# Experts of a mixture in plain fp32 on sub-blocks of 32 rows, in four column strips of TensorE, instead of three fp32r products on blocks of 128 rows

## The chip, the cores and the metric

One core of a Trainium2 chip (trn2). The metric is the device time of one execution in microseconds; times below are of one core, the only one used.

## The reference

A decoder trunk of two layers on 512 tokens of width 1024, everything in float32. Each layer has an input projection, an RG-LRU group and a latent attention group, an output projection, a layer norm, a mixture of 16 experts with two of them for each token, and a second layer norm. Only the mixture matters here:

```python
def moe_ffn(x2, router_w, router_bias, w_exp_gate, w_exp_up, w_exp_down):
...
    def expert_block(args):
        xb, e = args
        hb = jax.nn.silu(xb @ w_exp_gate[e]) * (xb @ w_exp_up[e])
        return hb @ w_exp_down[e]
```

Each expert's weights are two matrices of 1024x512 and one of 512x1024: 6.29 MB. The result of each token is the sum of its two experts' outputs, weighted by the router's gates. On the inputs given, the router sends 29 to 81 tokens to an expert in layer 0 and 38 to 83 in layer 1, 1024 assignments in each layer.

## The kernel before

The engines run hand-written programs that meet by semaphores; nothing reorders them. A layer's mixture goes as follows.

**Rows.** The router's counts are turned into a place for each assignment in a DRAM buffer `xbuf`, in blocks of 128 rows (P), at least one for each expert. POOL scatters the rows of `x` into it by eight indirect DMAs (L1428). For expert 0's first block the rows are picked on PE by a product with a selection matrix (L626) so that it needn't wait for the scatter. Every other block is fetched into the tile `xg` by a DMA on POOL's queue (L1432 the first, L1455 the rest), and its outputs are stored from `yb` to the same place (L1452); both carry 32, 64, 96 or 128 rows, by how many are filled. At the end eight indirect DMAs on POOL gather each token's two rows (L1490).

**Weights.** An expert's raw fp32 weights are 12 chunks of 128x1024 (RING is 12), of which chunks 0 to 3 are gate, 4 to 7 up and 8 to 11 down. SP loads them as six pairs of 1 MB (L321, L324 and L328 are the first ones), each when the raw chunks that it overwrites have been split. The split makes two fp32r halves: ACT writes `hi` (L886), DVE `lo` = raw - `hi` (L1286).

**Products.** `mm3` (L380, L381, L382) adds three fp32r products 128x512: hi x hi, hi x lo, lo x hi. A block has 48 of them for gate and up (banks 0 and 1) and 24 for down (banks 5 and 6). PE's order in a block is: gate and up, eight transposes of the next block's rows (L604, after the wait on xg_in), the down product of the block before, four transposes of this block's hidden rows (L648). So the down product of a block runs behind the gate and up products of the next. ACT and DVE evacuate: silu of bank 0, the product `hb`, both halves of the turned rows and of the turned hidden rows, the output copies (L899, L900).

**Loops.** All engines loop over the 16 experts and, inside, over an expert's blocks (always one on these inputs). What PE waits for in a block is `xbl` (turned rows split), `w_lo` (weights split), `xg_in` (rows landed), `hbd` (hidden rows), `htl` (their turned halves) and `yevd` (output bank free). `w_used` tells ACT that a chunk's halves may be overwritten.

Of the kernel before, what the change touches and what calls it, by code (L numbers as in the profile page):

```python
# [5 lines left out]
F32 = mybir.dt.float32  # L6
# [6 lines left out]
P = 128  # L13
# [28 lines left out]
MAX_BLOCKS = N_EXP - 1 + SEQ * 2 // P  # L42
# [55 lines left out]
def build(nc, a, out):  # L98
    with ExitStack() as ctx:
# [20 lines left out]
        raw_b = at(82, "raw_b", [P, RING - RA, CH])  # L120
        hi_b = at(114, "hi_b", [P, RING - RA, CH], F32R)
        lo_b = at(146, "lo_b", [P, RING - RA, CH], F32R)
# [24 lines left out]
        xg = at(179, "xg", [P, D])  # L147
        xb_hi = at(183, "xb_hi", [P, DT, P], F32R)
        xb_lo = at(187, "xb_lo", [P, DT, P], F32R)
        rwg = at(205, "rwg", [P, DT * N_EXP])  # L150
        choose = at(191, "choose", [P, TT, P])
        ht_hi = at(191, "ht_hi", [P, FT, P], F32R)
        ht_lo = at(193, "ht_lo", [P, FT, P], F32R)
        sg = at(195, "sg", [P, F_EXP])
        hb = at(197, "hb", [P, F_EXP])
        yb = at(199, "yb", [P, D])

        N_BLK = MAX_BLOCKS + 2
        by_exp = at(199, "by_exp", [P, 2, N_BLK, N_EXP])
# [5 lines left out]
        def hi(j):  # L165
            return hi_a[:, j, :] if j < RA else hi_b[:, j - RA, :]

        def lo(j):
            return lo_a[:, j, :] if j < RA else lo_b[:, j - RA, :]

        def raw(j):
            return raw_a[:, j, :] if j < RA else raw_b[:, j - RA, :]
# [19 lines left out]
        def cols(n):  # L192
# [20 lines left out]
        blk0, filled_rows = sel[:, 0:N_BLK], masked[:, 0:N_BLK]  # L213
        brows = cols(N_BLK).bitcast(I32)
# [4 lines left out]

        xbuf = nc.dram_tensor("xbuf", (MAX_BLOCKS + 2, P, D), F32).ap()  # L220
        spare = nc.dram_tensor("spare", (1, P), F32).ap()
        xrows = xbuf.rearrange("b p d -> (b p) d")

# [8 lines left out]
            rwd lbm lbd cntd chain_d mixs_l mixs_m nz lnm lnm_p chosen scd rowsd c4d xal  # L232
            xbt hbt sgs hbd xbh xbh2 xbl htt hth htl yevd allst
# [3 lines left out]
        pair_in = [sem(f"pair_in{i}") for i in range(PAIRS)]  # L237
        w_hi = [sem(f"w_hi{j}") for j in range(RING)]
        w_lo = [sem(f"w_lo{j}") for j in range(RING)]
        w_used = [sem(f"w_used{j}") for j in range(RING)]  # L240
# [7 lines left out]
                   vd=2 * TT, stdd=2 * TT, lnx=2 * TT, lng=2 * TT, lnb=TT + 1, lnp=TT - 1, lnm=TT + 1, rwd=1, lbm=1, lbd=1, cntd=1, lnm_p=TT - 1, x1d=TT, x1e=TT, lg=TT, sgd=TT,  # L248
                   used_d=1, pfx=1, nbd=1, mixs_l=1, mixs_m=1, chosen=1, scd=1, rowsd=1, c4d=1, xal=TT, allst=1, sp_abs=1, sp_exp=1, pad=1)
        RAW_IN = [16 * len(range(RA + i, N_CHUNK, RA)) for i in range(RA)]  # L250

# [32 lines left out]
        with nc.Block() as block:  # L284
            @block.sync
            def _(sp):
# [11 lines left out]
                one, two = sp.alloc_register("sp_one"), sp.alloc_register("sp_two")  # L298
                sp.wait_ge(cst_in, 16)
                for ly in range(DEPTH):  # L300
                    due = layer(ly)
                    sp.dma_start(par[:, :], a["par"][ly]).then_inc(S["par_in"], 16)
                    for n in range(RA, N_CHUNK):
# [3 lines left out]
                        if ly == 0 and n < RA + (MAX_BLOCKS + 3) // 2:  # L307
                            for b in range(2 * (n - RA), min(2 * (n - RA) + 2, MAX_BLOCKS + 2)):
                                sp.dma_start(xbuf[b], cst[:, 0:D]).then_inc(filled, 16)
# [25 lines left out]
                    for t in range(PAIRS):  # L335
                        sp.wait_ge(w_lo[2 * t], N_EXP * ly + 2)
                        sp.wait_ge(w_lo[2 * t + 1], N_EXP * ly + 2)
                        land(1, [t])
                    with sp.Fori(1, N_EXP - 1) as e:
                        sp.reg_add(one, one, 1)  # L340
                        sp.reg_add(two, two, 1)
                        for t in range(PAIRS - 2):
                            sp.wait_ge(w_lo[2 * t], two)
                            sp.wait_ge(w_lo[2 * t + 1], two)
                            land(e + 1, [t])
# [21 lines left out]
            def _(pe):  # L367
# [7 lines left out]
                for ly in range(DEPTH):  # L375
# [248 lines left out]
                    for c in range(DT):  # L624
                        for i in range(TT):
                            m = nc.tensor.matmul(bank[2 + c // 4][:, c % 4 * P:(c % 4 + 1) * P], x[:, i, c * P:(c + 1) * P], choose[:, i, :], start=(i == 0), stop=(i == TT - 1))  # L626
                        if c % 4 == 3:
                            m.then_inc((S["xbt"], S["hbt"])[c // 4], 1)
# [942 lines left out]
```

## Time and profile before

| | us |
|---|---|
| median of 3 runs | 1258.54 (1257.52 to 1261.98) |
| profiled execution | 1260.19 |
| its span | 1258.6 |
| PE busy | 1114.3 (89%) |
| DVE busy | 936.4 (74%) |
| ACT busy | 808.8 (64%) |
| POOL busy | 148.3 (12%) |
| mean granted clock of PE | 0.949 of full |
| moved by DMA | 298.14 MB, mean 237 GB/s |

The span runs from the first to the last instruction; 1.6 us of the profiled execution lie outside it. Busy shares are means over stages of different kinds: the mixture of layer 0 lies between about 284 and 597 us, that of layer 1 between about 908 and 1219 us. A matmul's record is longer than the distance to the next one, since matmuls are pipelined.

### The profile page before, as it was taken

To read this page: it belongs to the slowest core of one execution; us is meant where nothing else is said; L and a number is where in the kernel's file an instruction comes from. 1 tells how busy PE (TensorE), PEld (TensorE's weight loads), DVE (VectorE), ACT (ScalarE), POOL (GpSimd) and SP (SyncE) were. 2 spreads that over 40 slices of the span, in tenths; PEclk is the share of its full clock that TensorE was granted. 3 is DMA by queue.
4 is the path that set the end of the run, shared out by engine and by line. 5 is a ranking of instruction groups with operands and counts; after the bars stand their busy time and mean duration, and the time that the engine had idled before them with its cause. 6 is when DMAs were issued, how large, how long until landed. Compare 5 with 4: busy or idle time off the path is not lost.

```text
span 1258.6 us, 17713 instructions
## 1 busy us (share of the span) xinstructions
PE 1114.3 (89%) x5264; PEld 902.4 (72%) x5265; DVE 936.4 (74%) x1204; ACT 808.8 (64%) x1053; POOL 148.3 (12%) x142
## 2 busy tenths in 40 slices
PE   7999989996999999997189999899979999999940
PEld 6877666885788888886068776668857888888830
DVE  5358475688899999995753674847888999999736
ACT  4334754363899999994232356543639999999721
POOL 0200010002000000000712000110210000000026
PEclk9999999997999999999579999999989999999985
DMA  9942111138999999976412220211599999999643
GB/s 361 357 140 76 46 64 70 67 148 347 357 395 384 406 394 390 392 292 223 182 54 98 76 76 34 67 67 68 205 358 371 401 394 396 398 408 398 254 129 131
DMA packets 55191, 298.14 MB, mean 237 GB/s; under 512 B 6896, under 2 KB 7152, under 8 KB 30064
## 3 DMA queue, kind: packets, MB, share of 16 engines
q1 hardware_dynamic: 44208, 259.36, 53.8%
q0 software_dynamic: 10944, 38.28, 8.5%
q8 instruction: 22, 0.36, 0.1%
q14 instruction: 17, 0.14, 0.0%
HBM read 263.54 MB, written 34.08 MB: 236 GB/s over the span
## 4 chain that ended last, share of the span: by engine, by line
PE 76%; DVE 10%; DMA 4%; ACT 4%; issue 3%; POOL 3%; POOLq 0%; ACTq 0%; SPq 0%; DVEq 0%
PE bank L380 22%; PE bank L382 21%; PE bank L381 21%; PE bank L604 2%; DVE x L1364 2%; POOL xbuf L1428 2%; PE bank L490 1%; DMA raw_a<-we_in 1%; DMA xg<-xbuf 1%; PE bank L566 1%; PE bank L648 1%; DMA yg<-xbuf,small 1%; PE bank L482 1%; PE bank L481 1%; DVE xc L1113 1%
## 5 line engine op out<-in xcount | busy, mean ns | idle before, releaser
L1286 DVE TENSOR_TENSOR lo_b<-raw_b,hi_b 128x1024 fp32r<-128x1024 f32 x240 | 280.3, 1217 | 30.6 <-ACT hi_b L886 30.2
L886 ACT ACTIVATE hi_b<-raw_b 128x1024 fp32r<-128x1024 f32 x240 | 237.6, 1055 | 2.7 <-PE bank L382 2.7
L1286 DVE TENSOR_TENSOR lo_a<-raw_a,hi_a 128x1024 fp32r<-128x1024 f32 x120 | 138.9, 1219 | 8.3 <-ACT hi_a L886 8.1
L696 ACT ACTIVATE hi_a<-raw_a 128x1024 fp32r<-128x1024 f32 (+1 forms) x62 | 61.6, 999 | 112.6 <-PE bank L382 112.6
L886 ACT ACTIVATE hi_a<-raw_a 128x1024 fp32r<-128x1024 f32 x120 | 117.2, 1048 | 0.3
L380 PE MATMUL bank<-hi_a,xb_hi 128*128 128x512 f32 x256 | 105.4, 412 | 9.2 <-DVE xb_lo L1292 4.9
L380 PE MATMUL bank<-xt_hi,hi_a 128*128 128x512 f32 x272 | 108.7, 400 | 3.8 <-DVE xt_lo L976 3.8
L382 PE MATMUL bank<-xt_hi,lo_a 128*128 128x512 f32 x272 | 107.1, 394 | 0.0
L381 PE MATMUL bank<-xt_lo,hi_a 128*128 128x512 f32 x272 | 107.0, 394 | 0.0
L380 PE MATMUL bank<-hi_b,ht_hi 128*128 128x512 f32 x256 | 102.7, 401 | 1.7 <-ACT yb L900 1.7
L382 PE MATMUL bank<-hi_a,xb_lo 128*128 128x512 f32 x256 | 102.0, 398 | 0.0
L381 PE MATMUL bank<-lo_a,xb_hi 128*128 128x512 f32 x256 | 101.7, 397 | 0.0
L382 PE MATMUL bank<-hi_b,ht_lo 128*128 128x512 f32 x256 | 100.1, 391 | 0.0
L381 PE MATMUL bank<-lo_b,ht_hi 128*128 128x512 f32 x256 | 99.7, 389 | 0.0
L382 PE MATMUL bank<-hi_b,xb_lo 128*128 128x512 f32 x256 | 99.7, 389 | 0.0
L380 PE MATMUL bank<-hi_b,xb_hi 128*128 128x512 f32 x256 | 99.6, 389 | 0.0
L381 PE MATMUL bank<-lo_b,xb_hi 128*128 128x512 f32 x256 | 99.6, 389 | 0.0
L991 DVE TENSOR_TENSOR lo_a<-raw_a,hi_a 128x1024 fp32r<-128x1024 f32 (+1 forms) x62 | 71.3, 1152 | 18.2 <-ACT hi_a L696 18.2
L380 PEld LDWEIGHTS bank<-hi_a,xb_hi 128*128 128x128 f32 x256 | 49.5, 194 | 20.2 <-DVE xb_lo L1292 5.7
L380 PEld LDWEIGHTS bank<-xt_hi,hi_a 128*128 128x128 f32 x272 | 52.0, 191 | 15.7 <-DVE lo_a L969 2.9
L380 PE MATMUL bank<-hi_a,n_hi 128*128 128x512 f32 x144 | 60.3, 419 | 1.7 <-ACT v L740 1.7
L381 PEld LDWEIGHTS bank<-xt_lo,hi_a 128*128 128x128 f32 x272 | 52.0, 191 | 11.1 <-issue 0.5
(254 smaller groups left out, 2318.9 us busy)
## 6 DMA issues: line engine op xcount, KB each, us to landing
raw_b<-we_in SPq DMA_DIRECT2D x128, 1024.0 KB, 7.8
raw_a<-we_in SPq DMA_DIRECT2D x64, 1024.0 KB, 8.0
raw_a<-wm_in SPq DMA_DIRECT2D x54, 512.0 KB, 4.3
xbuf<-cst SPq DMA_DIRECT2D x25, 512.0 KB, 7.3
xbuf<-yb POOLq DMA_DIRECT2D x17, 384.0 KB, 7.0
raw_a<-wm_in SPq DMA_DIRECT2D x16, 384.0 KB, 3.0
xg<-xbuf POOLq DMA_DIRECT2D x16, 384.0 KB, 8.3
lnbc<-ln_in SPq DMA_DIRECT2D x4, 1024.0 KB, 7.7
```

The lines of the kernel that those rows point to most:

```text
L380: nc.tensor.matmul(o, wh, mh, start=first, stop=False)
L381: nc.tensor.matmul(o, wh, ml, start=False, stop=False)
L382: return nc.tensor.matmul(o, wl, mh, start=False, stop=last)
L481: nc.tensor.matmul(o[:, 0:w], q[:, h, i * P:w], kn[:, h, 0:w], start=True, stop=False)
L482: nc.tensor.matmul(o[:, 0:w], q[:, HEADS + h, i * P:w], kr[:, 0:w], start=False, stop=False)
L604: m = nc.tensor.transpose(bank[2 + half][:, c % 4 * P:(c % 4 + 1) * P], xg[:, c * P:(c + 1) * P], ident)
L696: nc.scalar.activation(hi(n % RA)[:, 0:w], raw(n % RA)[:, 0:w], ACT.Copy).then_inc(S["a_hi"], 1)
L886: nc.scalar.activation(hi(j), raw(j), ACT.Copy).then_inc(w_hi[j], 1)
L991: nc.vector.tensor_tensor(lo(n % RA)[:, 0:w], raw(n % RA)[:, 0:w], f(hi(n % RA)[:, 0:w]), ALU.subtract).then_inc(S["a_lo"], 1)
L1286: nc.vector.tensor_tensor(lo(j), raw(j), f(hi(j)), ALU.subtract).then_inc(w_lo[j], 1)
L1364: link(nc.vector.scalar_tensor_tensor(out=x[:, i, :], in0=yg[:, 2 * i + k, :], scalar=gate[:, k * TT + i:k * TT + i + 1], in1=x[:, i, :], ...
L1428: pool.indirect_dma_start(out=xrows, out_offset=bass.IndirectOffsetOnAxis(ap=idx[:, c:c + 1], axis=0), in_=x[:, i, :], in_offset=None).the ...
```

## The change

The mixture works on sub-blocks of 32 rows (SUB). `xbuf` holds sub-blocks; each expert has at least one. Weights stay plain fp32: no halves are made, and the space of raw and halves becomes one `ring` of 36 chunks, three experts' raw weights (DEEP is 3). The experts loop is unrolled, and each engine loops over the sub-blocks of an expert, their count read from memory.

PE's products of a sub-block have the turned rows as the stationary side (128x32) and 256 columns of weights as the moving side. The four LANES write to the output partitions 0 to 31, 32 to 63, 64 to 95 and 96 to 127 of one bank: for gate and up lanes 0 and 1 hold up, lanes 2 and 3 gate; for down the four lanes are the four quarters of the output's 1024 columns. A row of `x` lies in the same way in a tile: its four quarters in four groups of 32 partitions. So fetch and store move 128 runs of 256 elements.

ACT issues both: the fetch (L890) behind Silu, after a wait on `xg_in` for the fetch before it, and the store (L900) after waits on `yevd` and on `yst` for the store before it. POOL copies the fetched slot to `xs`, from where PE turns it. The first two sub-blocks are picked on PE. DVE takes over the output's evacuation. Two small transposes on PE tell SP that gate and up chunks (`gu_free`) or down chunks (`dn_free`) of an expert may be overwritten.

```diff
+SUB = 32
+LANES = P // SUB
+WIDE = D // LANES
+DEEP = 3
...
+        ring = at(34, "ring", [P, DEEP * RING, CH])
...
+            return ring[:, (DEEP - 1 - e % DEEP) * RING + j, :]
...
+        def lanes(ap):
+            return ap.rearrange("b r (j c) -> (b j) r c", j=LANES)
...
+                    def load(e, pairs):
+
+                        for t in pairs:
+                            first = (DEEP - 1 - e % DEEP) * RING + 2 * t
+                            sp.dma_start(ring[:, first:first + 2, :], a["we"][ly, e, t].rearrange("p (c n) -> p c n", c=2)).then_inc(pair_in[e % DEEP][t], 16)
+
+                    sp.wait_ge(*due("pv", HEADS))
+                    sp.wait_ge(*due("nrm_l", QT + KT + LT))
+                    load(0, GATE_UP)
+                    load(0, (4, 5))
+                    sp.wait_ge(*due("nrm_l", sum(SQ_GROUPS)))
+                    load(1, (4, 5))
                     sp.wait_ge(*due("a_lo", N_CHUNK))
-                    for t in range(RA // 2):
-                        sp.dma_start(raw_a[:, 2 * t:2 * t + 2, :], a["we"][ly, 0, t].rearrange("p (c n) -> p c n", c=2)).then_inc(pair_in[t], 16)
                     sp.wait_ge(*due("opd", 2 + TT))
-                    for t in range(RA // 2, PAIRS):
-                        sp.dma_start(raw_b[:, 2 * t - RA:2 * t - RA + 2, :], a["we"][ly, 0, t].rearrange("p (c n) -> p c n", c=2)).then_inc(pair_in[t], 16)
-                    def land(e, pairs):
-                        for t in pairs:
-                            dst = raw_a[:, 2 * t:2 * t + 2, :] if 2 * t < RA else raw_b[:, 2 * t - RA:2 * t - RA + 2, :]
-                            sp.dma_start(dst, a["we"][ly, bass.ds(e, 1), t].rearrange("e p n -> (e p) n").rearrange("p (c n) -> p c n", c=2)).then_inc(pair_in[t], 16)
-
-
-
-                    sp.reg_mov(one, N_EXP * ly + 1)
-                    sp.reg_mov(two, N_EXP * ly + 2)
+                    load(1, GATE_UP)
+                    load(2, GATE_UP)
+                    load(2, (4, 5))
...
+                    sp.dma_start(xg[:, 2:3, :], lanes(xbuf[2:3])).then_inc(S["first_in"], 16)
+                    for e in range(DEEP, N_EXP):
+                        sp.wait_ge(*due("gu_free", e - DEEP + 1))
+                        load(e, GATE_UP)
+                        sp.wait_ge(*due("dn_free", e - DEEP + 1))
+                        load(e, (4, 5))
...
+                        for i in range(TT):
+                            for j in range(LANES):
+                                m = nc.tensor.matmul(bank[3][j * SUB:(j + 1) * SUB, 0:WIDE], choose[:, which, i, :], x[:, i, j * WIDE:(j + 1) * WIDE], start=(i == 0), stop=(i == TT - 1))
+                        m.then_inc(S["xrd"], 1)
...
+                    def turn_next():
+                        pe.wait_ge(S["xcp"], gc)
+                        turn_x(xs)
+                        pe.reg_add(gc, gc, 1)
+
+                    def freed(name):
+                        nc.tensor.transpose(bank[7][0:SUB, 0:SUB], ident[0:SUB, 0:SUB], ident[0:SUB, 0:SUB]).then_inc(S[name], 1)
+
+                    def gate_up(e):
+
+                        for k in range(DT):
+                            if k % 4 == 0:
+                                pe.wait_ge(*landed(ly, e, k // 4))
+                                pe.wait_ge(*landed(ly, e, 2 + k // 4))
+                            for j in range(LANES):
+                                c0 = k % 2 * F_EXP + j % 2 * WIDE
+                                m = nc.tensor.matmul(bank[0][j * SUB:(j + 1) * SUB, 0:WIDE], xt[:, k % 2, k // 2, :], chunk(e, 4 * (1 - j // 2) + k // 2)[:, c0:c0 + WIDE], start=(k == 0), stop=(k == DT - 1))
+                        m.then_inc(S["gud"], 1)
...
-                        for j in range(8, RING):
-                            pe.wait_ge(w_lo[j], lapd)
-                            for half in range(2):
-                                m = mm3(bank[5 + half][:, :], ht_hi[:, j - 8, :], ht_lo[:, j - 8, :], hi(j)[:, half * HALF:(half + 1) * HALF], lo(j)[:, half * HALF:(half + 1) * HALF], j == 8, j == RING - 1)
-                            m.then_inc(w_used[j], 1)
+                        pe.wait_ge(S["hth"], gd)
+                        for t in range(FT):
+                            if t % 2 == 0:
+                                pe.wait_ge(*landed(ly, e, 4 + t // 2))
+                            for j in range(LANES):
+                                m = nc.tensor.matmul(bank[5][j * SUB:(j + 1) * SUB, 0:WIDE], ht[:, t % 2, t // 2, :], chunk(e, 8 + t)[:, j * WIDE:(j + 1) * WIDE], start=(t == 0), stop=(t == FT - 1))
+                        m.then_inc(S["yd"], 1)
...
-                            for side in range(2):
-                                for j in range(4 * side, 4 * side + 4):
-                                    pe.wait_ge(w_lo[j], lap)
-                                    for kk in range(2):
-                                        k = 2 * (j % 4) + kk
-                                        m = mm3(bank[side][:, :], xb_hi[:, k, :], xb_lo[:, k, :], hi(j)[:, kk * F_EXP:(kk + 1) * F_EXP], lo(j)[:, kk * F_EXP:(kk + 1) * F_EXP], k == 0, k == DT - 1)
-                                    m.then_inc(w_used[j], 1)
-                            pe.wait_ge(xg_in, turn_goal)
-                            turn_x(0, S["xbt"])
-                            turn_x(1, S["hbt"])
-                            with pe.If(pe.snap(gm, min_val=0, max_val=MAX_BLOCKS) > 0):
-                                down()
+                            if e:
+                                with pe.If(b < 1):
+                                    freed("gu_free")
+                            gate_up(e)
+                            if e == 0:
+                                with pe.If(b < 1):
+                                    pe.wait_ge(*due("chosen1", 1))
+                                    pick_rows(1)
+                                    pe.wait_ge(*due("xgd", 2))
+                                    turn_x(xg[:, 1, :])
+                                with pe.If(b > 0):
+                                    turn_next()
+                            else:
+                                turn_next()
+                            if e:
+                                with pe.If(b < 1):
+                                    down(e - 1)
+                                    freed("dn_free")
+                            with pe.If(b > 0):
+                                down(e)
                             pe.wait_ge(S["hbd"], g)
-                            for c in range(FT):
+                            for c in range(2):
...
+                    def fetch():
+
+                        act.wait_ge(xg_in, x_goal)
+                        act.dma_start(xg[:, bass.ds(act.snap(xslot, min_val=0, max_val=3), 1), :], lanes(xbuf[bass.ds(act.snap(xrow, min_val=0, max_val=MAX_SUBS + 2), 1)])).then_inc(xg_in, 16)
...
+                        act.wait_ge(S["yevd"], gy)
+                        act.wait_ge(yst, y_goal)
+                        act.dma_start(lanes(xbuf[bass.ds(act.snap(yrow, min_val=0, max_val=MAX_SUBS - 1), 1)]), yb[:, bass.ds(act.snap(yslot, min_val=0, max_val=3), 1), :]).then_inc(yst, 16)
...
+                            nc.scalar.activation(sg[0:2 * SUB, :], bank[0][2 * SUB:P, 0:WIDE], ACT.Silu).then_inc(S["sgs"], 1)
+                            if e == 0:
+                                act.wait_ge(scat, 16 * 2 * TT * (ly + 1))
+                            fetch()
+                            if e == 0:
+                                with act.If(b > 0):
+                                    store()
+                            else:
+                                store()
...
+                            nc.vector.tensor_tensor(hb[0:2 * SUB, :], bank[0][0:2 * SUB, 0:WIDE], sg[0:2 * SUB, :], ALU.mult).then_inc(S["hbd"], 1)
...
+                            nc.vector.tensor_copy(xt[:, :, :, :], bank[2][:, 0:WIDE].rearrange("p (k j r) -> p k j r", k=2, r=SUB)).then_inc(S["xbl"], 1)
+                            if e == 0:
+                                with dve.If(b > 0):
+                                    take_y()
+                            else:
+                                take_y()
+                            dve.wait_ge(S["htt"], g)
+                            nc.vector.tensor_copy(ht[:, :, :, :], bank[4][:, 0:2 * P].rearrange("p (c h r) -> p c h r", c=2, r=SUB)[:, :, 0:2, :]).then_inc(S["hth"], 1)
...
+                    def take_rows():
+
+                        pool.wait_ge(*due("first_in", 16))
+                        pool.wait_ge(xg_in, x_goal)
+                        pool.wait_ge(S["xbt"], gt)
+                        nc.gpsimd.tensor_copy(xs[:, :], xg[:, bass.ds(pool.snap(slot, min_val=0, max_val=3), 1), :].rearrange("p o n -> p (o n)")).then_inc(S["xcp"], 1)
```

The order of the instructions shows three places. First PE, the products of one block, before; `w_lo8` is the split of chunk 8, `ht_hi` and `ht_lo` the halves of the turned hidden rows:

```order
L604 MATMUL bank<-cst,xg 128x128 [waits xg_in]
L604 MATMUL bank<-cst,xg 128x128 x7
L644 COMPARE_AND_BRANCH
L380 MATMUL bank<-hi_b,ht_hi 128x512 [waits w_lo8,htl,yevd]
L381 MATMUL bank<-lo_b,ht_hi 128x512
L382 MATMUL bank<-hi_b,ht_lo 128x512
L380 MATMUL bank<-hi_b,ht_hi 128x512
L381 MATMUL bank<-lo_b,ht_hi 128x512
L382 MATMUL bank<-hi_b,ht_lo 128x512
```

And PE at the first sub-block of expert 1 now; `pair_in1_2` is the third pair of the ring's second expert, L615 a small transpose that carries `gu_free`:

```order
L652 COMPARE_AND_BRANCH [waits xbl]
L615 MATMUL bank<-cst 32x32
L652 UNCONDITIONAL_BRANCH
L625 MATMUL bank<-ring,xt 32x256 [waits pair_in1_2,pair_in1_0]
L625 MATMUL bank<-ring,xt 32x256 x15
L625 MATMUL bank<-ring,xt 32x256 [waits pair_in1_3,pair_in1_1]
L625 MATMUL bank<-ring,xt 32x256 x15
L606 MATMUL bank<-cst,xs 128x128 [waits xcp]
L606 MATMUL bank<-cst,xs 128x128
L612 REGISTER_ALU
L666 COMPARE_AND_BRANCH
L636 MATMUL bank<-ring,ht 32x256 [waits pair_in0_4,hth,yevd]
```

A block's 48 gate and up matmuls of 512 columns have become 32 of 256 columns for a sub-block, eight transposes two, and the waits on splits are waits on landed pairs.

Second ACT, the whole loop body of a sub-block now (before, it held the splits, Silu and the copies):

```order
L921 ACTIVATE sg<-bank 64x256 [waits gud]
L890 ISA [waits xg_in]
L890 DMA xg<-xbuf 128x1x256
L891 ISA
L894 REGISTER_ALU
L900 ISA [waits yst,yevd]
L900 DMA xbuf<-yb 4x32x256
```

and POOL's store of a block before:

```order
L1466 ISA [waits yevd]
L1466 TENSOR_LOAD small
L1466 ISA x2
L1440 COMPARE_AND_BRANCH
L1441 COMPARE_AND_BRANCH
L1452 ISA
L1452 DMA xbuf<-yb 128x1024
```

Fetch and store have moved from POOL's queue to ACT's, and each now stands behind a wait on the landing of its predecessor (xg_in, yst).

Third SP, the loads now, from the first of the mixture on:

```order
L331 DMA ring<-we_in 128x2048 [waits nrm_l,pv]
L331 DMA ring<-we_in 128x2048 x5
L331 DMA ring<-we_in 128x2048 [waits nrm_l]
L331 DMA ring<-we_in 128x2048
L331 DMA ring<-we_in 128x2048 [waits opd,a_lo]
L331 DMA ring<-we_in 128x2048 x9
L345 DMA xg<-xbuf 128x1x256 [waits scat]
L331 DMA ring<-we_in 128x2048 [waits gu_free]
L331 DMA ring<-we_in 128x2048 x3
L331 DMA ring<-we_in 128x2048 [waits dn_free]
L331 DMA ring<-we_in 128x2048
```

Before, only six pairs of expert 0 were loaded ahead of the scatter (wait scat); now three experts are, and each later expert waits for gu_free and dn_free.

## Rows read from the trace of the kernel before

**Rows 1.** The page, sections 1 and 2: busy time by engine; granted clock in tenths.
```profile
PE 1114.3 (89%) x5264; PEld 902.4 (72%) x5265; DVE 936.4 (74%) x1204; ACT 808.8 (64%) x1053; POOL 148.3 (12%) x142
...
PEclk9999999997999999999579999999989999999985
```

**Rows 2.** Stretches: us, busy us of each engine, granted clock, DMA share, GB/s.
```profile
300.00:332.00 32.00, 23.66 (x96) 19.04 (x96) 23.39 (x24) 21.81 (x25) 1.06 (x2) 0.78 0.99 379
332.00:550.00 218.00, 217.76 (x1024) 180.79 (x1025) 201.21 (x199) 211.48 (x248) 12.49 (x24) 0.99 1.01 390
...
950.00:1175.00 225.00, 222.37 (x1054) 184.78 (x1053) 208.73 (x206) 220.27 (x258) 13.03 (x25) 1.00 1.01 394
```

**Rows 3.** The page, section 5: groups; busy us, mean ns, idle before.
```profile
L1286 DVE TENSOR_TENSOR lo_b<-raw_b,hi_b 128x1024 fp32r<-128x1024 f32 x240 | 280.3, 1217 | 30.6 <-ACT hi_b L886 30.2
L886 ACT ACTIVATE hi_b<-raw_b 128x1024 fp32r<-128x1024 f32 x240 | 237.6, 1055 | 2.7 <-PE bank L382 2.7
```

**Rows 4.** Timeline of PE in layer 0: start us, us, instruction.
```profile
415.61 1.03 PE L604 MATMUL bank<-cst,xg 128*128 128x128 f32 x8
416.40 0.47 PE L380 MATMUL bank<-hi_b,ht_hi 128*128 128x512 f32 x1
416.71 0.39 PE L381 MATMUL bank<-lo_b,ht_hi 128*128 128x512 f32 x1
416.94 0.40 PE L382 MATMUL bank<-hi_b,ht_lo 128*128 128x512 f32 x1
...
433.34 0.93 PE L604 MATMUL bank<-cst,xg 128*128 128x128 f32 x7
```

**Rows 5.** Timeline of PE, attention of layer 0, and one router product.
```profile
38.19 0.55 PE L407 MATMUL bank<-par,rw 128*16 128x1 f32 x16
...
186.53 0.60 PE L481 MATMUL bank<-kn,q 128*128 128x256 f32 x2
186.96 0.59 PE L482 MATMUL bank<-kr,q 128*128 128x256 f32 x2
...
193.98 1.02 PE L481 MATMUL bank<-kn,q 128*128 128x512 f32 x2
194.84 1.02 PE L482 MATMUL bank<-kr,q 128*128 128x512 f32 x2
```

**Rows 6.** The page, section 3: packets, MB and share of each DMA queue.
```profile
q1 hardware_dynamic: 44208, 259.36, 53.8%
q0 software_dynamic: 10944, 38.28, 8.5%
```

**Rows 7.** DMA issues: count, KB each, median us to landing.
```profile
xg<-xbuf POOLq DMA_DIRECT2D x16, 384.0 KB, 8.3
...
xg<-xbuf POOLq DMA_DIRECT2D x12, 256.0 KB, 7.3
...
out_dram<-x SPq DMA_DIRECT2D x4, 512.0 KB, 2.6
...
xg<-xbuf POOLq DMA_DIRECT2D x2, 512.0 KB, 8.5
...
xg<-xbuf POOLq DMA_DIRECT2D x4, 128.0 KB, 2.4
```

**Rows 8.** Timelines: SP behind the scatter, ACT at the end of each mixture.
```profile
295.37 0.81 SPq L328 DMA_DIRECT2D raw_a<-we_in  x2
...
919.36 0.80 SPq L328 DMA_DIRECT2D raw_a<-we_in  x2
...
591.04 0.59 ACT L900 ACTIVATE yb<-bank 128x512 f32<-128x512 f32 x1
...
1212.04 0.59 ACT L900 ACTIVATE yb<-bank 128x512 f32<-128x512 f32 x1
```

More of the change, by code:

```diff
@@ L236, in build @@
         raw_in = [sem(f"raw_in{i}") for i in range(RA)]
[L237 to L240, printed above, removed]
+        pair_in = [[sem(f"pair_in{r}_{t}") for t in range(PAIRS)] for r in range(DEEP)]
         gath = [sem(f"gath{i}") for i in range(TT)]
@@ L335, in _ @@
[L335 to L345, printed above, removed]
-                        with sp.If(e > 1):
-                            for t in range(PAIRS - 2, PAIRS):
-                                sp.wait_ge(w_lo[2 * t], one)
-                                sp.wait_ge(w_lo[2 * t + 1], one)
-                                land(e, [t])
@@ L367, in _ @@
             def _(pe):
[L368 removed]
+                g, gx, gd, gc = (pe.alloc_register(n) for n in ("pe_g", "pe_gx", "pe_gd", "pe_gc"))
                 pe.reg_mov(g, 1)
@@ L623, in _ @@
                     pe.wait_ge(*due("chosen", 1))
[L624 to L628, printed above, removed]
+                    pick_rows(0)
+                    pe.wait_ge(*due("xgd", 1))
@@ L629, in _ @@
+                    turn_x(xg[:, 0, :])
                     pe.wait_ge(*due("nbd", 1))
-                    with pe.Fori(0, N_EXP) as e:
-                        blocks = pe.value_load(nblk[0:1, bass.ds(e, 1)], min_val=1, max_val=TT)
-                        with pe.Fori(0, blocks):
+                    pe.wait_ge(*due("hbz", 1))
+                    for e in range(N_EXP):
+                        blocks = pe.value_load(nblk[0:1, e:e + 1], min_val=1, max_val=SEQ // SUB)
+                        with pe.Fori(0, blocks) as b:
@@ L868, in _ @@
                     transposed_out(1)
-                    upper_0(range(0, 1))
                     normalise(0, 3)
@@ L938, in _ @@
+                            act.reg_add(g, g, 1)
+                    store()
+                    act.wait_ge(xg_in, x_goal)
+                    act.wait_ge(yst, y_goal)
+                    nc.scalar.activation(lbias[0:N_EXP, :], lbias[0:N_EXP, :], ACT.Copy).then_inc(S["allst"], 1)
                     if ly < DEPTH - 1:
@@ L1295, in _ @@
-                    lower_0(range(0, 2))
-                    lower_x()
-                    lower_0(range(2, 8))
-                    link(nc.vector.tensor_scalar(blk0, iota[:, 0:N_BLK], float(P), None, ALU.mult))
-                    link(tt(cnt, cnt, first[:, 0:N_EXP], ALU.add))
-                    mine, before = by_exp[:, 0], by_exp[:, 1]
-                    ends = cnt.unsqueeze(1).to_broadcast([P, N_BLK, N_EXP])
-                    starts = first[:, 0:N_EXP].unsqueeze(1).to_broadcast([P, N_BLK, N_EXP])
@@ L1305, in _ @@
-                    tt(mine, ends, wide(blk0, N_EXP), ALU.subtract)
-                    link(tt(before, starts, wide(blk0, N_EXP), ALU.is_gt))
-                    link(nc.vector.tensor_scalar(mine, mine, 0.0, float(P), ALU.max, ALU.min))
-                    link(tt(before, before, mine, ALU.mult))
-                    link(tt(mine, mine, before, ALU.subtract))
-                    link(nc.vector.tensor_reduce(filled_rows, mine, AX.X, ALU.add))
-                    nc.vector.tensor_copy(brows, filled_rows).then_inc(S["rowsd"], 1)
+                    for i in range(TT):
+                        m = nc.vector.tensor_scalar(choose[:, 1, i, :], iota[:, SUB:2 * SUB], dstk[:, i:i + 1], None, ALU.is_equal)
@@ L1313, in _ @@
+                    link(m)
+                    for i in range(TT):
+                        m = nc.vector.scalar_tensor_tensor(out=choose[:, 1, i, :], in0=iota[:, SUB:2 * SUB], scalar=dstk[:, TT + i:TT + i + 1], in1=choose[:, 1, i, :], op0=ALU.is_equal, op1=ALU.add)
+                    m.then_inc(S["chosen1"], 1)
                     link(tt(tmp, s_e, oh1, ALU.mult))
@@ new lines, in _ @@
+                    pool.reg_mov(slot, 2)
+                    for e in range(N_EXP):
+                        blocks = pool.value_load(nblk[0:1, e:e + 1], min_val=1, max_val=SEQ // SUB)
+                        with pool.Fori(0, blocks) as b:
+                            if e == 0:
+                                with pool.If(b > 0):
+                                    take_rows()
+                            else:
+                                take_rows()
+                    pool.reg_add(gt, gt, 2)
```

328 lines of the change are left out of this document (107 added, 221 removed).

## The prediction

> **What bounds the kernel now.** I read the page's totals first: PE is busy 89% of the span and its granted clock is near full almost everywhere [rows 1]. Then the table of stretches, since only the MoE stages change. In both MoE stretches PE is busy over 98% of the time, at full clock, and the DMA share is 1.0 at 390 to 394 GB/s [rows 2]: two resources are full at once. DVE and ACT are also near full, mostly with the weight splits, 240 long operations of each in one group alone [rows 3]. The timeline of PE gives the period: the eight transposes of x rows come at 415.61 and again at 433.34 us, so one block of 128 rows, one expert, takes 17.73 us [rows 4]. In that time an expert's six loads arrive, 6.29 MB in all, at 393 GB/s 16.0 us. So DMA stands only 1.7 us behind PE: whatever is taken from PE, an expert's weights cannot arrive faster than 16.0 us.
>
> **What the change does to the amount of work.** Routing of the given inputs, counted from the reference, makes 40 sub-blocks of 32 rows in each layer (2.5 for an expert, every expert 1 to 3), where there were 16 blocks. Weights are still loaded once for an expert.
>
> PE, one sub-block: 32 gate/up matmuls in 8 groups of four strips and 16 down matmuls in 4 groups, each 256 wide, fp32. A plain fp32 matmul 256 wide starts 0.43 us before its successor, one 512 wide 0.86 us [rows 5]; that is a full-array price. If the four strips of a group run side by side, a group costs 0.43 us. Issue doesn't forbid it: 16 matmuls with loads of 16 columns each began within 0.48 us [rows 5], 0.03 us each. So 12 x 0.43 = 5.2. Four transposes 128x128, by the eight at 415.61 (0.79 us to the next matmul, which then takes 0.31 to its successor where 0.23 is usual): 0.109 each [rows 4], 0.44 in all. At each of four switches between dependent pieces the last record lasts 0.16 us longer than matmuls are apart (0.39 against 0.23) [rows 4]: 0.64. Branch, register and the semaphore of the copied tile: no row isolates them; nothing to 0.6, I take 0.3. Sum **6.6 us for a sub-block**, 16.5 for an expert against 17.73.
>
> DVE and ACT lose all splits (360 each) and keep two to four short operations on a sub-block; sg and its product on 64x256 are nearer to 0.3 than to the 0.6 us of ACT's 128x512 copy [rows 8]. PE's turn and the down product of the sub-block before (about 2 us) hide them; without that cover about 1 us more. POOL's copy of the fetched rows (128x256) precedes the turn and is one sub-block ahead. These cost nothing while the rows are there in time.
>
> DMA, one sub-block: a fetch and a store, each 128 pieces of 1 KB, where there were up to 128 pieces of 4 KB for a block. Queue q0 took 8.5% of 16 engines for 10944 packets of 3.5 KB: 156 ns each; q1 245 ns for 5.9 KB [rows 6]. In proportion a 1 KB piece is 43 ns, by the line through both 63; I take 50. 256 x 0.05 / 16 = 0.8 us, so an expert needs 16.0 + 2.5 x 0.8 = 18.0 us, **7.2 for a sub-block**. That is above PE's 6.6; with three experts loaded ahead it binds only partly.
>
> **The term that decides: the fetch.** Before, POOL's own queue fetched a block once in 17.7 us, a landing of 8.3 us was hidden [rows 7]. Now ACT issues one for each sub-block, and its wait on xg_in lets it issue only when the fetch before has landed: one is in flight, although the tile has four slots. The store behind it waits for its own predecessor (yst), and both use ACT's queue. So a sub-block can't take less than one landing. Rows for it: xg fetches beside weight loads took 8.3 us for 96 pieces, 7.3 for 64, 8.5 for 128 [rows 7]. The slope is 1 us for 32 pieces, so 128 pieces are 8.5 to 9.3. The lower end is a transfer with nothing beside it: 128 pieces in 2.6 us [rows 7]. Weights now keep the engines busy 7.2 of each 9 us, so the loaded rows are nearer: 8.9. Landing, semaphore, ACT's registers and issue: 0.3 more. Counting the quiet part at PE's 6.6, 1 = 7.2/9.2 + (P - 7.2)/6.6 gives P = 8.6; against that the store's 128 pieces share the queue, which the old rows don't hold to this extent. I take **P = 9.2 us**, ends 8.3 and 10.2.
>
> **The sum.** In layer 0 the scatter lands at 295.4 (SP's loads behind it start at 295.37 and 919.36 [rows 8]). Sub-blocks 0 and 1 are picked on PE and run before; the third waits for its first fetch, alone on its way 2.4 us by the 128 KB row [rows 7], POOL's copy and turn: 300.0, and 924.0 in layer 1. Then 38 periods and 2.7 for the last down, copy and store's issue. Before, the last copy of outputs ends at 591.6 and 1212.6 [rows 8].
> Layer 0: 300 + 38 x 9.2 + 2.7 = 652.3, that is +60.7. Layer 1: 924 + 349.6 + 2.7 = 1276.3, +63.7. Everything else as it was. 1260.2 + 124.4 = 1384.6 for the profiled execution (span 1258.6 and 1.6 outside); the median of the runs is 1.6 below it. **Forecast 1384 us**; P of 8.3 to 10.2 gives 1315 to 1460.
>
> One page bears directly on this term. The Trainium skill, "DMA: Bandwidth & Descriptors", section "Why a DMA increments its semaphore by 16 and not by 1", says that a transfer goes to as many engines as the largest number up to 16 that divides the slowest dimension of both sides. The DRAM side of these transfers is [4][32][256], the other [128][256]: four engines of 16. No row here shows such a transfer. By that page of the Trainium skill the sum would be that of the third rival.
>
> **Rivals.**
> 1. *Faster: landing is short.* A transfer of 128 KB took 2.4 us, ACT's queue is another than POOL's, and pieces are small. If a fetch lands in under 6.3 us on the mean, PE's 6.6 binds: 300 + 250.8 + 2.7 = 553.5 (-38.1) and 1177.5 (-35.1), **1185**; with DMA's 7.2 instead, 1233. It decides from a period under 7.45. Against: every fetch beside loads took 7 us and more. Chance 0.22.
> 2. *Strips only partly side by side.* 0.545 a group instead of 0.43 makes P = 7.9 if the fetch is hidden: 602.9 and 1226.9, 1284 (1250 to 1330). Nothing in the trace uses strips. Chance 0.05. The Trainium skill, "TensorE: Matmul & The Clock Gate", Part 3, gives three column tiles 2.38 times the rate of one; scaled to four, as an estimate, that is this 0.545.
> 3. *The transfers go through few engines.* If four engines carry the 256 pieces of a sub-block, each spends 64 x 0.05 = 3.2 us on them beside weights: 24.0 us for an expert there, which alone gives no less than 1348. The latency comes on top. 32 pieces on an engine, each behind a weight piece of 8 KB (0.33 by the line through [rows 6], 0.38 together), are 12 us and about 2 more. An expert's 48 weight pieces on an engine last 18.4 us so, in which 1.3 fetches land; the other 1.2 sub-blocks run at 6.6. P = 10.5: 701.7 and 1325.7, **1482** (1348 to 1550). Chance 0.16. It is what that section of the Trainium skill would make of this kernel.
> 4. *The passes of fp32 stand in each other's way.* Every fp32 matmul shows two records [rows 5]. If the second pass of a strip blocks the next strip's start, a group takes 0.94: P = 12.7, about 1650. Chance 0.08.
> 5. *Strips serial*: a group is 4 x 0.43, P = 22, about 2360. Chance 0.04. The change then doesn't do what it says.
>
> **How the numbers follow.** The forecast's case has 0.42; 0.03 is left for none of these. A measurement of this kernel can tell about 0.5% (6 us) from no change: 1252 to 1265. Under it: rival 1 and a little of rival 2: 0.24. Within: 0.04. Over it: forecast, 3, 4, 5 and most of 2: 0.72. The range takes the forecast's own 1315 to 1460, all of rival 3 and nearly all of rival 1: **1180 to 1550**; out of it are 4, 5, the rest and a margin for misjudged ends, 0.2. Most of the chance is on one side of the kernel before; the forecast's own range is 1315 to 1460.
>
> **What would show it.** In the changed profile, MoE stretches should run from about 300 to 652 and from 924 to 1276. ACT's fetch issues (L890) should be 9 us apart, each right behind the landing of the one before; landings of xg about 9 us; PE busy 6.6 of 9.2 us and idle before L606 until POOL's copy (xcp), POOL idle until a DMA; DMA share near 0.8. Right in PE's term: 12 groups in 5.2 us, two records each, four strips overlapping in time. Rival 1: PE busy over 95% there, or DMA share 1.0, and fetch issues tied to L921 instead of a landing. Rival 2: the same with groups of 0.55. Rival 3: landings over 10 us. Rivals 4 and 5: PE never idle and groups of 0.9 or 1.7. I would be wrong beyond all this if PE's idle pieces lowered its granted clock: 1.00 in MoE now, 0.78 in the stretch with the wait of 7 us at the start [rows 2]; at half of it P would be 13.

## The result, and the profile after

The changed kernel takes 1429.07 us (median of 4 runs, 1427.79 to 1433.5) against 1259.62 us: 1.135 times as long, 95% interval 1.132 to 1.139. The forecast was 1384, its own range 1315 to 1460, the whole range 1180 to 1550. The profiled execution has a span of 1431.7 us against 1258.6 (it is the slowest of the four, 1433.5 us).

The page after, sections 1 to 4, to be read beside [rows 1, 6]; q10 is ACT's queue, and the last line gives shares of the chain of work that ended last:

```profile
PE 1105.8 (77%) x10612; PEld 714.1 (50%) x10612; DVE 518.0 (36%) x1007; ACT 300.3 (21%) x503; POOL 139.6 (10%) x154
...
PEclk9999999986898889879579999999878798898795
DMA  9422025857865757753412220257677576676614
...
q1 hardware_dynamic: 42744, 253.33, 45.5%
q10 hardware_dynamic: 21120, 20.97, 4.5%
...
DMA xbuf<-yb 34%; PE bank L625 8%; PE bank L375 6%; PE bank L376 6%; PE bank L377 6%; PE bank L636 4%; DMA xg<-xbuf 3%; DVE x L1333 2%; PE bank L485 1%; DMA xbuf<-x,small 1%; DMA yg<-xbuf,small 1%; PE bank L673 1%; PE bank L477 1%; PE bank L476 1%; POOL xbuf L1393 1%
```

DVE and ACT have lost their splits (518 and 300 us busy, from 936 and 809). PE is as busy as before in a longer span, and DMA is no longer full in the mixtures. The stretches say the same, to be read beside [rows 2]; columns are us, busy us of each engine, granted clock, DMA share, GB/s:

```profile
300.00:676.00 376.00, 280.78 (x3895) 146.19 (x3899) 53.25 (x156) 15.77 (x39) 15.45 (x39) 0.85 0.66 254
...
640.00:676.00 36.00, 35.32 (x566) 19.27 (x569) 8.24 (x24) 1.96 (x6) 2.00 (x5) 1.00 0.37 126
1016.00:1389.00 373.00, 281.00 (x3900) 146.50 (x3900) 53.57 (x157) 14.56 (x39) 15.63 (x39) 0.84 0.65 250
```

In the mixture of layer 0 PE is busy 281 of 376 us, DMA at two thirds. Only at the end, from 640 us, where the experts' last weights have landed and the DMA share falls to 0.37 (some loads for the next layer), does PE have work nearly all the time: 35.32 of 36 us. The table of waits (engine, line, waited for; us, times, longest) says for what the engines wait:

```profile
POOL xs L1401 <- DMA xg<-xbuf: 507.9, 42, 23.2
...
ACT sg L921 <- DMA xbuf<-yb: 366.4, 30, 22.1
ACT sg L921 <- PE bank L625: 277.8, 44, 8.5
```

ACT's Silu ends 366 us of idle time when a *store* lands: the wait on yst stands in front of it in ACT's program. POOL's copy waits 508 us for fetches. The table puts the whole of an idle time down to one landing, though the wait for the fetch before (xg_in) stands in front of Silu too. Added up over ACT's timeline, both layers, ACT stands 172 us between Silu and the fetch's issue, and 212 us in front of the store's issue when its copy on DVE was done and only the store before was missing. In the chain that ended last, the stores' landings have 34% and the fetches' 3%. One such place on ACT's timeline (start us, us, what; in brackets the idle time before and its end):

```profile
369.43 0.38 ACT L921 ACTIVATE sg<-bank 64x256 f32<-64x256 f32 x1 [9.92 <-DMA xbuf<-yb]
375.09 0.59 ACTq L890 DMA_DIRECT2D xg<-xbuf  x1
376.32 0.61 ACTq L900 DMA_DIRECT2D xbuf<-yb  x1
378.14 0.38 ACT L921 ACTIVATE sg<-bank 64x256 f32<-64x256 f32 x1 [8.33 <-DMA xbuf<-yb]
391.21 1.07 ACTq L890 DMA_DIRECT2D xg<-xbuf  x1
395.06 0.62 ACTq L900 DMA_DIRECT2D xbuf<-yb  x1
396.11 0.38 ACT L921 ACTIVATE sg<-bank 64x256 f32<-64x256 f32 x1 [17.59 <-DMA xg<-xbuf]
```

Of the 8.33 us in front of the Silu at 378.14, ACT spent the first 5.3 waiting for a fetch, although the line names the store. The fetch issued at 375.09 is followed by the next one only at 391.21, when it has landed: 16.1 us. The store of 376.32 holds the one of 395.06 in the same way: 18.7 us. The same stretch on PE:

```profile
379.96 3.66 PE L625 MATMUL bank<-ring,xt 128*32 128x256 f32 x64 [0.43 <-issue]
391.69 0.69 PE L606 MATMUL bank<-cst,xs 128*128 128x128 f32 x2 [8.07 <-POOL xs L1401]
392.31 3.22 PE L636 MATMUL bank<-ring,ht 128*32 128x256 f32 x32
```

PE waits 8.07 us for the rows, and then the down product takes 3.22 us where it takes 1.93 elsewhere (next fence): the granted clock had fallen to the half level (1.2 GHz) in the wait, as two short stretches show (columns as above):

```profile
384.00:388.00 4.00, 0.00 (x0) 0.00 (x0) 0.00 (x0) 0.00 (x0) 0.00 (x0) 1.00 1.01 370
...
391.00:394.00 3.00, 2.31 (x18) 1.09 (x22) 0.00 (x0) 0.00 (x0) 0.40 (x1) 0.50 0.25 98
```

Where fetches are in time, the same loop looks like this:

```profile
403.25 0.44 PE L606 MATMUL bank<-cst,xs 128*128 128x128 f32 x2
...
403.62 1.93 PE L636 MATMUL bank<-ring,ht 128*32 128x256 f32 x32
...
405.49 0.44 PE L673 MATMUL bank<-cst,hb 128*128 128x128 f32 x2
...
405.99 3.66 PE L625 MATMUL bank<-ring,xt 128*32 128x256 f32 x64
...
409.58 0.44 PE L606 MATMUL bank<-cst,xs 128*128 128x128 f32 x2
```

A sub-block takes 6.33 us there (403.25 to 409.58). The 32 gate and up products take 3.59 us to the next instruction; alone they would take 32 x 0.43 = 13.8 by [rows 5]. So the four strips run side by side, 3.8 times as fast.

**The sum against the trace.** POOL's first copy is at 299.83 us. The last output copies end at 677.0 and 1389.4 us, so layer 0's mixture ends 85.4 us later than before (forecast 60.7). The period is (677.0 - 300 - 2.7) / 38 = 9.85 us, forecast 9.2. The mixture of layer 1 adds 83.9 from its own scatter on (forecast 63.7), and its scatter lands 7.5 us later after layer 0's end than before, which the forecast had at nothing: about 3 us until the gather's results, 3 between, 1.6 in the scatter, now beside ten pairs of weights (10 MB) loaded ahead. The three parts are 176.8 us; the span grew by 173.1, since what follows the last output copy of layer 1 is 3.7 us shorter (42.3 us, before 46.0).

### The profile page after: what moved, and what is told of

It reads as the page before. It is cut to its first block, busy times and chain, and to the rows that moved or that the text cites. A ratio compares the mean times of both kernels' runs of the same rounds, so it can differ in the third digit from the quotient of the medians.

```text
span 1431.7 us, 27133 instructions
## 1 busy us (share of the span) xinstructions
PE 1105.8 (77%) x10612; PEld 714.1 (50%) x10612; DVE 518.0 (36%) x1007; ACT 300.3 (21%) x503; POOL 139.6 (10%) x154
## 4 chain that ended last, share of the span: by engine, by line
DMA 40%; PE 37%; issue 10%; DVE 8%; ACT 2%; POOL 1%; ACTq 1%; POOLq 0%; DVEq 0%; SPq 0%
DMA xbuf<-yb 34%; PE bank L625 8%; PE bank L375 6%; PE bank L376 6%; PE bank L377 6%; PE bank L636 4%; DMA xg<-xbuf 3%; DVE x L1333 2%; PE bank L485 1%; DMA xbuf<-x,small 1%; DMA yg<-xbuf,small 1%; PE bank L673 1%; PE bank L477 1%; PE bank L476 1%; POOL xbuf L1393 1%
## 5 line engine op out<-in xcount | busy, mean ns | idle before, releaser
L625 PE MATMUL bank<-ring,xt 128*32 128x256 f32 x5120 | 337.5, 422 | 6.3 <-issue 4.7
L1303 DVE TENSOR_TENSOR hb<-bank,sg 64x256 f32<-64x256 f32 x80 | 33.3, 417 | 607.9 <-ACT sg L921 607.9
L625 PEld LDWEIGHTS bank<-ring,xt 128*32 128x32 f32 x5120 | 181.8, 121 | 136.9 <-issue 56.3
L636 PE MATMUL bank<-ring,ht 128*32 128x256 f32 x2560 | 170.9, 412 | 0.8 <-DVE yb L1290 0.7
L673 PE MATMUL bank<-cst,hb 128*128 128x128 f32 x160 | 40.6, 341 | 120.7 <-DVE hb L1303 120.4
L636 PEld LDWEIGHTS bank<-ring,ht 128*32 128x32 f32 x2560 | 80.5, 117 | 65.8 <-issue 29.8
L606 PE MATMUL bank<-cst,xs 128*128 128x128 f32 x156 | 36.8, 321 | 72.0 <-POOL xs L1401 72.0
L377 PEld LDWEIGHTS bank<-xt_hi,lo_a 128*128 128x128 f32 x272 | 51.8, 190 | 11.0
L377 PE MATMUL bank<-hi_a,n_lo 128*128 128x512 f32 x144 | 56.7, 394 | 0.0
L376 PE MATMUL bank<-lo_a,n_hi 128*128 128x512 f32 x144 | 56.6, 393 | 0.0
## 6 DMA issues: line engine op xcount, KB each, us to landing
ring<-we_in SPq DMA_DIRECT2D x192, 1024.0 KB, 10.5
```

The source lines that it names most:

```text
L376: nc.tensor.matmul(o, wh, ml, start=False, stop=False)
L377: return nc.tensor.matmul(o, wl, mh, start=False, stop=last)
L606: m = nc.tensor.transpose(bank[2][:, c * P:(c + 1) * P], rows[:, c * P:(c + 1) * P], ident)
L625: m = nc.tensor.matmul(bank[0][j * SUB:(j + 1) * SUB, 0:WIDE], xt[:, k % 2, k // 2, :], chunk(e, 4 * (1 - j // 2) + k // 2)[:, c0:c0 + WID ...
L636: m = nc.tensor.matmul(bank[5][j * SUB:(j + 1) * SUB, 0:WIDE], ht[:, t % 2, t // 2, :], chunk(e, 8 + t)[:, j * WIDE:(j + 1) * WIDE], start ...
L673: m = nc.tensor.transpose(bank[4][:, c * P:(c + 1) * P], hb[:, c * P:(c + 1) * P], ident)
```

## The experiments

In all of them the period of a sub-block is what is asked for. Four theories were on record: A, a transfer with a slowest dimension of 4 is carried by four of the 16 DMA engines; B, a transfer of 128 pieces takes 9 us beside loads whatever its form; C, gaps between the runs are slow; D, one transfer in flight makes the period.

**e1_fetch_rows.** The tile holds a row as four neighbouring partitions, so that a fetch is 128 runs one behind the other; DVE's copy puts them in order.

```diff
-                        act.dma_start(xg[:, bass.ds(act.snap(xslot, min_val=0, max_val=3), 1), :], lanes(xbuf[
+                        act.dma_start(xg[:, bass.ds(act.snap(xslot, min_val=0, max_val=3), 1), :].rearrange("p o c -> p (o c)"), by_row(xbuf[
...
+            return ap.rearrange("b r (j c) -> (b r j) c", j=LANES)
```

> Theory A: fetch and store each go through only four of the 16 DMA engines, because the slowest dimension of their DRAM side is 4; each of the 32 pieces of a transfer on such an engine stands behind a piece of weights, so the transfers take 10 to 20 us while weights are loaded. Here the fetch alone is turned so that its 128 pieces lie one behind the other in DRAM and its slowest dimension is 128. By A fetches land in about 5 us even beside weights, the store still takes some 12, the period of a sub-block falls from 9.8 to about 8.3 us and the time to about 1315 us. Theory B (as in the forecast): a transfer of 128 pieces beside weight loads takes 9 us whichever way its dimensions lie, and the chain of single transfers makes the period: the time stays near 1429. Theory C: the pieces are slow because runs of 1 KB are read with gaps of 4 KB; then it gains here as by A.

1383.03 us (1.100 of before, 1.096 to 1.105). A fetch now has a median of 2.1 us:

```profile
q10 hardware_dynamic: 22080, 20.98, 4.8%
...
xg<-xbuf ACTq DMA_DIRECT2D x80, 128.0 KB, 2.1
```

ACT now stands only 20 us in front of the fetch's issue, but 269 in front of the store's (212 before this edit). The gain is 46 us where A had 114: the fetch is as short as A says, the size is missed, since the store behind it in ACT's program is as slow as ever.

**e2_store_lanes.** The store as four DMAs of one lane each, the fetch as it was.

```diff
+                        for j in range(LANES):
+                            act.dma_start(xbuf[bass.ds(row, 1), :, j * WIDE:(j + 1) * WIDE].rearrange("b r c -> (b r) c"), yb[j * SUB:(j + 1) * SUB, bass.ds(place, 1), :].rearrange("p o c -> p (o c)")).then_inc(yst, 16)
```

> The store alone is cut into four DMAs, one for each lane of 32 partitions, whose slowest dimension is 32; the pieces and their addresses in DRAM stay as they are, with gaps. ACT issues three more DMAs of 0.6 us in each sub-block. A: stores land in about 6 us, the fetch still takes some 12; about 1315 us. B: no gain, rather some us more for the issues, 1429 to 1450. C: no gain either, since the gaps stay. So this one tells A from C.

1414.02 us (1.122, 1.117 to 1.127): 15 us faster, nearer to B's and C's figures than to A's. The wait has moved here too: ACT stands 79 us for the stores' landing and 229 for the fetches' (172 in the changed kernel). Alone it settles nothing.

**e3_both.** Both edits.

> Both edits. A: no landing is waited for any longer; PE's 6.3 us or the DMA engines' 7.2 us a sub-block bind: 1175 to 1235 us, below the kernel before (1259). B: 1384 to 1440.

1269.89 us (1.0085, 1.005 to 1.012). B and C fall: the store's edit, which changes neither a piece nor a gap, is worth 113 us beside e1 where it was worth 15 alone. Each transfer that was left slow held ACT by itself, as the waits of e1 and e2 show. A's figure of 1235 at most is missed by 35 us. A piece of the timeline and the DMA issues (median us to landing) say why:

```profile
401.51 0.38 ACTq L893 DMA_DIRECT2D xg<-xbuf  x1
...
402.17 0.41 DVE L1295 COPY yb<-bank 128x256 f32 x1
...
407.32 1.86 ACTq L905 DMA_DIRECT2D xbuf<-yb  x4
409.75 0.38 ACT L926 ACTIVATE sg<-bank 64x256 f32<-64x256 f32 x1 [8.36 <-DMA xg<-xbuf]
```

```profile
q10 hardware_dynamic: 26880, 21.00, 5.3%
...
xg<-xbuf ACTq DMA_DIRECT2D x80, 128.0 KB, 7.3
xbuf<-yb ACTq DMA_DIRECT2D x320, 32.0 KB, 5.2
```

The fetch goes out 0.1 us behind the Silu before it, but the store waits 4.7 us after its copy on DVE is done, until the store before has landed; then its four issues take 1.9 us. Silu's line names the fetch (27 of its waits, 212 us, do), but ACT stood only 20 us in front of fetches and 161 in front of stores whose copy was done. With a single store in flight, a landing beside weights is still waited for, though 16 engines carry it: here theory D is at work.

**e4_no_loads.** The changed kernel, SP's loads of experts 3 to 15 left out.

```diff
                         sp.wait_ge(*due("gu_free", e - DEEP + 1))
-                        load(e, GATE_UP)
                         sp.wait_ge(*due("dn_free", e - DEEP + 1))
-                        load(e, (4, 5))
```

> The kernel as changed, but the weights of experts 3 to 15 are not loaded; each uses those of one of the first three (outputs are others, and so is the routing of layer 1: only layer 0 is to be read). If the landings are long because pieces stand behind weight pieces on the same engines, then without them a transfer takes 3 to 4 us, PE is never idle in layer 0's mixture, a sub-block takes 6.3 us and the mixture ends at about 545 us instead of 676. If the transfers are slow by themselves (B without the loads' part), the period stays over 8 us.

1167.6 us (one run; its outputs are others, so only layer 0 counts); layer 0's last output copy is at 545.95 us, where A expected about 545 and the changed kernel has 676.6, and PE is busy 32.00 of 32 and 168.00 of 168 us (stretches, columns as above):

```profile
300.00:332.00 32.00, 32.00 (x489) 16.88 (x491) 6.55 (x19) 2.81 (x5) 2.01 (x5) 0.95 0.13 41
332.00:500.00 168.00, 168.00 (x2689) 90.23 (x2685) 37.12 (x108) 10.30 (x27) 10.86 (x27) 1.00 0.14 43
```

With one transfer in flight and its form unchanged, PE is never idle in these stretches once no weights travel. So it is beside the weights that the landings become long.

**e5_two_flying.** Two fetches and two stores may be on their way; form unchanged.

```diff
-                        act.wait_ge(xg_in, x_goal)
+                        for i in range(2):
+                            with act.If(act.snap(x_par, min_val=0, max_val=1) < 1 if i == 0 else act.snap(x_par, min_val=0, max_val=1) > 0):
+                                act.wait_ge(xg_in[i], x_goal[i])
```

> The changed kernel with its transfers as they are (slowest dimension 4), but two fetches and two stores may be on their way: one semaphore for the even and one for the odd ones, on ACT, DVE and POOL. Theory A (four engines carry them): those engines themselves are full; 64 pieces of a sub-block at 0.05 us and their share of weights, 19 pieces at 0.31 us, are 9.1 us, and a second transfer only stands behind the first in the same queue: 1350 to 1420 us. Theory D, my forecast's own term (one transfer in flight makes the period): it gains nearly all, about 1235 us.

1381.03 us (1.0955, 1.092 to 1.099): as A says, far from D's 1235. Now PE waits 175 us (30 times) for POOL's copy, which waits for a fetch; in the changed kernel it waited 120 us for hb, which stands behind Silu, and 72 for the copy. With the form unchanged, a second transfer in flight is worth 48 of the 170 us.

**e6_both_two_flying.** e3's forms and e5's semaphores.

> Both transfers over 16 engines (as in e3_both) and two of each in flight. In e3_both ACT still waits 27 times for a fetch and 14 times for a store in its loop; a loaded fetch takes 7.3 us there. If that wait is what holds e3_both at 1270, the period falls from about 7.5 us to what the DMA engines need, 7.2 us, or to PE's 6.3 where they are ahead: 1215 to 1240 us. If the DMA engines bind already (their share is 0.89 in the middle of the mixture), it stays within 1255 to 1275.

1180.44 us, 0.938 of the kernel before (0.936 to 0.940): faster than both kernels, and than expected. The stretches:

```profile
332.00:500.00 168.00, 165.17 (x2640) 89.99 (x2636) 38.78 (x106) 9.91 (x26) 10.47 (x26) 1.00 1.02 418
...
920.00:1145.00 225.00, 215.77 (x3431) 119.30 (x3423) 52.68 (x141) 13.61 (x36) 13.48 (x34) 1.00 0.91 368
```

PE is busy 98% at full clock and DMA is full in layer 0, at 418 GB/s against 390 from 332 to 550 us in [rows 2]. A fetch takes 10.2 us here, longer than in e3, and nobody on ACT waits for it: Silu's 75 waits are for PE, and ACT stands 15 us in front of fetches and 2 in front of stores whose copy was done.

The four times make a square (us). A second flight is worth 48 us in the first row and 89 in the second:

| | one in flight | two in flight |
|---|---|---|
| slowest dimension 4 | 1429.1 | 1381.0 |
| both over 16 engines | 1269.9 | 1180.4 |

**e7_lane_outer.** Gate and up with the lane as the outer loop.

```diff
-                        for k in range(DT):
...
-                            for j in range(LANES):
+                        for j in range(LANES):
+                            for k in range(DT):
```

> The changed kernel, with gate_up's loops exchanged: all eight products of one lane, then the next lane, so that successive matmuls use the same strip. If strips run side by side only when successive matmuls address different ones, the 32 matmuls take 32 x 0.43 = 13.8 us instead of 3.5, a sub-block 16.6 us, the whole about 1960 us. If PE reorders or overlaps them anyway, 1429.

1778.03 us, one run, under the 1960 expected. On PE's timeline the 32 products take 11.50 us:

```profile
409.43 11.50 PE L624 MATMUL bank<-ring,xt 128*32 128x256 f32 x64
420.86 0.44 PE L606 MATMUL bank<-cst,xs 128*128 128x128 f32 x2
```

So strips overlap when successive matmuls address different ones; in this order they gain little: 11.43 us to the next instruction, 0.36 us a product, against 0.11 in the interleaved one. That it is 0.36 and not 0.43 wasn't expected and stays open.

**e8_store_halves.** The store as two DMAs of two lanes each: slowest dimension 2.

```diff
+                        for h in range(2):
+                            act.dma_start(xbuf[bass.ds(row, 1), :, 2 * h * WIDE:(2 * h + 2) * WIDE].rearrange("b r (j c) -> (b j) r c", j=2), yb[2 * h * SUB:(2 * h + 2) * SUB, bass.ds(place, 1), :]).then_inc(yst, 16)
```

> The changed kernel, its store cut in two DMAs of two lanes each, so that the slowest dimension is 2 (in e2_store_lanes four DMAs with 32, in the changed kernel one with 4). Pieces, addresses and their number are the same. If the number of engines goes by that dimension, each half is carried by two engines: ACT's queue then shows 132 packets for a fetch (128 and 4) and 2 x (64 + 2) for a store, the same sum, and if both halves go to the same two, each of these has 64 store pieces and 32 of the fetch in a sub-block beside its weights: 14.9 us of weight pieces and 2.5 x 96 x 0.046 = 11 us of small ones for an expert, 3.7 us more than on four engines, so the time rises by 100 us or more, to 1520 to 1650. If only the number of pieces or of DMAs matters, 1420 to 1440.

1552.43 us, one run: 123 us slower than the changed kernel, as the number of engines predicts, while four DMAs of dimension 32 made it faster. For the store, then, neither more DMAs nor the gaps are the cause; the dimension is. For the fetch no run separates the dimension from the gaps, since e1 changes both. The queue's count of packets is the sign of the engines:

```profile
q10 hardware_dynamic: 21120, 20.97, 4.2%
```

The sum fits 80 x (132 + 2 x 66). In each kernel the packets of ACT's queue over its 80 sub-blocks are the 256 pieces and one more for each engine of each transfer: 264 with dimensions 4 and 4 (4 + 4 more), 276 in e1 (16 + 4), 324 in e2 (4 + 4 x 16), 336 in e3 (16 + 64). With 16 engines for the halves e8 would have 292. The trace's own records of this queue agree: 20480 packets of 1 KB in each of the five, and 640, 1600, 5440, 6400 and, in e8, 640 of 4 bytes. At one time at most 7 packets of it are under way in the changed kernel and in e8, and up to 22 in e1 and e3.

## Why the prediction was right or wrong

**PE's work: right.** 6.6 us forecast, 6.33 measured. Eight groups take 3.59 us, 0.45 each where I had 0.43, and the strips run side by side. Rivals 4 and 5 fall, and rival 2 too: four strips run 3.8 times as fast as one. The Trainium skill, "TensorE: Matmul & The Clock Gate", Part 3, has 2.38 times for three column tiles; scaled to four, an estimate, that was 3.17, and here the measurement decides.

**DVE, ACT and POOL: right** as to busy time, but not as to order. Silu and the store wait stand in one program. I had priced the store's wait at nothing and named the fetch alone; ACT stands in front of both, 172 us for fetches and 212 for stores, and with it Silu, hb and PE. e1 shows it too: with short fetches the store's part grows to 269 us and only 46 of the 170 us are won.

**The term that decides: missed, and its price came out near by luck.** "Rows for it: xg fetches beside weight loads took 8.3 us": I took the landing of transfers of another form, with 64 to 128 rows as slowest dimension, and so a steady 9.2 us. In its place there are two regimes: about 6.3 us a sub-block where PE hardly waits for a landing (from 640 us on, and in e4), and single landings of 16.1 us (at 375 us) and 24.0 us (the fetch of 315.85, waited for until 339.83) beside the experts' weights. Their mean of 9.85 came close to my 9.2; that is luck and no proof of the term. The single flight, which I held for the cause, is worth 48 us by itself (e5), the transfers' form 159 (e3), both together 249 (e6). That is the mechanism of rival 3, to which I had given 0.16; its own figures were 10.5 us and 1482, too high by 53 us. The Trainium skill, "DMA: Bandwidth & Descriptors", "Why a DMA increments its semaphore by 16 and not by 1", gives the rule that theory A uses (as many engines as the largest number up to 16 that divides the slowest dimension of both sides), and here the packet counts of the changed kernel, e1, e2, e3 and e8 agree with it in every case.

**The DMA engines' own limit** was too high at 7.2 us a sub-block. In e6, where the DMA share is 1.02, layer 0 ends at 557.2 us with its last output copy; from POOL's first copy at 302.81, less the 2.7 at the end, over 38 sub-blocks that is 6.6 us.

**The layer's beginning:** right at 300.0 in layer 0 (299.83); in layer 1 short by the 7.5 us named above.

**The clock.** I named it as what would make me wrong beyond the sum, and it has a part. The gate and up products are busy 337.5 us, the down products 170.9; in e6, at a granted clock of 1.00 in the middle of both mixtures, 293.2 and 157.7. The 57 us that the changed kernel's products are busy longer go with the half level, which the records show after a wait of 8.07 us (3.22 against 1.93 us at 392.31). How much of it lies on the path was not isolated; in e4 and e6 the clock is 1.00 where the waits are gone.

**Direction and size.** Slower was right, by 170 us where 125 was forecast.

## What to carry to other kernels

When a tile's rows are cut into lanes, look at the shape that the DMA carries, not at its bytes: a leading dimension of 4 cost this kernel 159 us, and one of 2 in the store alone another 123, with pieces of the same size. Then give each small transfer in a loop a flight of two with a semaphore for each parity; only both together turned a loss of 13.5% into a gain of 6.2%. In a profile, take the pieces from a queue's packets: in these five kernels what is left over is the number of engines, summed over the transfers. And where an engine's program has several waits in a row, a table of waits names only one of them; the issues on its timeline show where it stood.

## What the runs showed of the hardware

- Four fp32 products 128x32 by 256 on four strips in turn took 0.45 us together (3.59 us for eight such groups), where one alone takes 0.43. The same products strip after strip took 0.36 each.
- Transfers of 128 pieces of 1 KB, with 4 as slowest dimension, had at most 7 packets under way at one time and took 16.1, 18.7 and 24.0 us at the places read above, beside weight loads of 1 MB. The store alone on 16 engines gained 15 us, the fetch alone 46, both 159.
- A fetch on 16 engines took 2.1 us in the median of e1 and 10.2 in e6, where DMA is full: the same transfer; ACT stands 20 and 15 us for it.
- With PE and DMA both full, e6 moved 418 GB/s in its middle stretch, more than the 390 to 394 of the kernel before.
